# Moving the last residual block of a decoder layer from the mixing stage into the output projection

## The edit

The mixing of half 1 keeps seven of the eight residual blocks of half 0. The eighth one is loaded by GpSimd in the output projection of half 1, behind the load of the gain `gm`; VectorE forms its h at the first weight tile and its u2 at the second, ScalarE's part stands before its first square of the stage, and the stores go ahead of those of the first chunk. The transposes are issued at tiles 4 to 11, one per tile, where they were at 1, 3, 5, 7, 9, 11, 12 and 13.

```diff
-        hp0 = spread(2 * TB, KC - 3)
+        hp0 = spread(2 * TB - 2, KC - 3)
         hp0 += [range(0)] * (KC - len(hp0))
-        TURNS = (1, 3, 5, 7, 9, 11, 12, 13)
+        TURNS = (4, 5, 6, 7, 8, 9, 10, 11)
...
             if hf == 1:
                 for c in range(KC - 2, KC):
                     scalar_hpass(e, 0, hp0[c])
+                scalar_hpass(e, 0, [2 * TB - 1])
...
                     jw = vector_uses(e, jw)
+                    if s == 1 and n == 0 and g == 0:
+                        vector_h(e, 0, TB - 1)
+                    elif s == 1 and n == 0 and g == 1:
+                        vector_u2(e, 0, TB - 1)
...
             e.dma_start(out=gm[s][:, :], in_=grow[1 if s < 2 else 3]).then_inc(s_gm[s], 16)
+            if s == 1:
+                pool_hload(e, 0, TB - 1)
+                pool_hstore(e, 0, TB - 1)
+                pool_u2store(e, 0, TB - 1)
             for n in range(nchunks):
```

## What the kernel has to compute

```python
proj = rms_norm(x, g1) @ w_in                 # q, k, v of two branches, forget logits, two gates
o_sb, o_fx = stick_breaking(...), forgetting(...)          # 8 heads of 128 each
merged = sigmoid(g_sb) * (o_sb @ w_branch_sb) + sigmoid(g_fx) * (o_fx @ w_branch_fox)
mix = merged @ w_out
h = x + rms_norm(mix, g_mix_post)
u2 = rms_norm(h, g_ffn_pre)
out = h + rms_norm((silu(u2 @ w_gate) * (u2 @ w_up)) @ w_down, g_ffn_post)
```

## The kernel as it stood

| what | value |
|---|---|
| median of 3 runs | 3653.42 us (3652.65 to 3672.68) |
| profiled execution: time, span of its slowest core | 3665.2 us, 3663.6 us |
| spans of its 8 cores | 3626.8 to 3663.6 us |
| TensorE busy | 3539.7 us (97% of the span) |
| VectorE, ScalarE, GpSimd busy | 61%, 39%, 9% |
| mean granted TensorE clock of the slowest core | 0.991 |
| output projection of half 1, TensorE | 1827.6 to 1946.1 us of the span |

### One profiled run, no edit

One profiled execution on the slowest core, in us unless ns is written; L12 is line 12 of the kernel. 1 busy time (PEld: TensorE's weight loads), 2 busy tenths in 40 slices (PEclk: granted clock), 3 DMA queues, 4 the chain that ended last, 5 costly groups with the idle time before them and its releaser, 6 DMA issues.

```text
span 3663.6 us, 59625 instructions; the slowest of 8 cores (3626.8 to 3663.6 us)
## 1 busy us (share of the span) xinstructions
PE 3539.7 (97%) x20420; PEld 1766.9 (48%) x20420; DVE 2221.6 (61%) x2230; ACT 1437.0 (39%) x2238; POOL 339.1 (9%) x467
## 2 busy tenths in 40 slices
PE   6999999999989999999999999999999999999999
PEld 6556555665634444444444444444444444444444
DVE  5788889788763333244437788873325777775233
ACT  5666767787861111122114444530102333342001
POOL 1000000000011111221210000000100000000001
PEclk9999999999999999999999999999999999999999
DMA  8566665887886347867796766655675677666568
GB/s 259 124 145 140 131 131 136 163 167 152 165 189 207 138 151 228 264 228 260 247 251 204 257 241 240 231 178 213 199 210 155 232 241 239 208 184 220 179 222 276
DMA packets 447733, 733.23 MB, mean 200 GB/s; under 512 B 335936, under 2 KB 336320, under 8 KB 400464
## 3 DMA queue, kind: packets, MB, share of 16 engines
q1 hardware_dynamic: 405392, 509.12, 49.0%
q0 software_dynamic: 40896, 216.10, 18.3%
q10 hardware_dynamic: 1152, 4.19, 0.3%
HBM read 567.77 MB, written 81.85 MB: 177 GB/s over the span
## 4 chain that ended last, share of the span: by engine, by line
PE 71%; DVE 11%; DMA 11%; issue 5%; ACT 2%; DVEq 0%; SPq 0%; POOL 0%; ACTq 0%; POOLq 0%
PE ps L829 19%; PE ps L890 18%; PE ps L798 9%; PE ps L737 8%; DVE Pr L1289 6%; PE ps L771 5%; DMA wsh<-wfg_t 3%; PE ps L732 3%; DMA wsh<-wfu_t 3%; PE ps L701 2%; PE ps L900 2%; PE ps L679 2%; DVE comb L1432 2%; DMA WT<-W 1%; DMA xb<-x 1%
## 5 line engine op out<-in xcount | busy, mean ns | idle before, releaser
L890 PE MATMUL ps<-u2T,comb 128*128 128x512 bf16 x2816 | 657.2, 380 | 23.9 <-ACT ps L1135 15.7
L1210 DVE CAST wbf<-wst 128x2048 bf16<-128x2048 f32 x250 | 318.8, 1291 | 449.1 <-PE ps L829 343.6
L1432 DVE TENSOR_TENSOR comb<-wsh,wsh 128x1024 bf16<-128x1024 f32 x440 | 519.9, 1217 | 77.3 <-DMA wsh<-wfg_t 26.7
L829 PE MATMUL ps<-wbf,aT 128*128 128x512 bf16 x2464 | 532.1, 379 | 0.0
L890 PE MATMUL ps<-ysum,comb 128*128 128x512 bf16 x2112 | 501.7, 381 | 3.1 <-DVE ps L1448 3.0
L737 PE MATMUL ps<-uT,wbf 128*128 128x512 bf16 x2112 | 496.7, 380 | 5.1 <-ACT sg L981 5.0
L890 PEld LDWEIGHTS ps<-u2T,comb 128*128 128x128 bf16 x2816 | 274.6, 98 | 363.2 <-issue 37.4
L798 PE MATMUL ps<-uT,wbf 128*128 128x512 bf16 x1856 | 404.8, 379 | 0.3 <-ACT sg L1046 0.3
L829 PEld LDWEIGHTS ps<-wbf,aT 128*128 128x128 bf16 x2464 | 241.1, 98 | 290.7
L1090 ACT ACTIVATE junk<-ps 128x512 bf16<-128x512 f32 x120 | 71.7, 597 | 688.2 <-DVE ost L1394 686.3
L1289 DVE TENSOR_TENSOR_SCAN Pr<-kp 128x2047 bf16<-128x2047 f32 (+15 forms) x128 | 309.8, 2421 | 43.6 <-ACT kp L1009 34.9
(11 more groups left out here) (133 smaller groups left out, 3440.5 us busy)
## 6 DMA issues: line engine op xcount, KB each, us to landing
wsh<-wfg_t SPq DMA_DIRECT2D x176, 512.0 KB, 7.2
wsh<-wfu_t SPq DMA_DIRECT2D x176, 512.0 KB, 7.3
wst<-wfd_t SPq DMA_DIRECT2D x88, 1024.0 KB, 6.7
wst<-wg_t SPq DMA_DIRECT2D x56, 1024.0 KB, 7.7
wst<-wqkv_t POOLq DMA_DIRECT2D x42, 1024.0 KB, 6.7
wst<-wo_t SPq DMA_DIRECT2D x32, 1024.0 KB, 7.2
wst<-wb_t SPq DMA_DIRECT2D x30, 1024.0 KB, 8.4
xs<-x SPq DMA_DIRECT2D x16, 1024.0 KB, 12.0
```

The lines of the kernel that those rows point to most:

```text
L829: ins = e.matmul(out=banks[tb], lhsT=lhs, rhs=w[:, k * 512:(k + 1) * 512], start=(g == 0 and k == 0), stop=(g == ng - 1 and k == 3))
L890: ins = e.matmul(out=banks[bank], lhsT=w[:, k, :], rhs=YS[t][:, k, :], start=(t in (M5, M4) and k == 0), stop=(k == 7), skip_group_check=True)
L1210: e.tensor_copy(out=flat(bf_tile(j)), in_=flat(stage(j))).then_inc(s_cast, 1)
L1432: e.tensor_tensor(out=flat(comb_tile(hf, q)), in0=flat(a), in1=flat(b), op=op).then_inc(s_cd, 1)
```

## On the chip

New time over old: 1.0043, so close to no change.

The change made the kernel slower: 3679.27 us median of 12 runs against 3662.53 us for the kernel before in the same series; the ratio of the two is 1.0043, 95% interval 1.0024 to 1.0061, or about 16 us (0.0043 x 3662.53). Three of the 12 runs of before and four of the 12 of after fell in a slower state of the chip, in which the cores of one die show a lower granted clock; ratios and means of cores are of the other runs, and the stage times of the run with the transposes alone, profiled in that state, are of its undisturbed die, on which before took 338.8 and 116.1 us. The kernel before had taken 3653.42 us in the three runs that the forecast started from, 9 us less than in this series.

The account below looks back on a forecast made before the run. TensorE was taken to set the time: 8 to 9 us gained in mixing, 4 to 12 lost to a new wait, transposes even, sum about zero (minus 5 to plus 5). Predicted 3652 us, range 3640 to 3666.

Parts of the forecast that it names:

- The gain in the mixing stage: Mixing stage of half 1: with one block less, TensorE's 6.84 us wait should go, giving back 8 to 9 us.
- The first eviction: Output projection: the late block's work brings VectorE to its first eviction about 26 to 34 us after the start, before 21.9.
- The new wait: Output projection, second column chunk: TensorE waits for banks evicted late, so 4 to 12 us come back.
- The first evictions, free of transposes, gain as much: Output projection, first evictions: no transposes beside them, gaining the 1 to 2 us that packed transposes cost the stores.
- The packed transposes: Output projection: eight transposes in eight successive tiles cost the stores perhaps another 1 to 2 us.
- The late landing of the block's loads: Output projection: loads issued behind the gain's; three MB instead of one land some 15 to 23 us after the start.

## Review

### Why the prediction was wrong: the gain was one core's, and the loss was counted without its tail

The main cause of the slowdown is that the transfers of the moved residual block were asked for only at the start of the output projection. VectorE then stood waiting for them in front of its first evictions, and the banks came back too late for the second chunk. With the loads alone put back into the mixing stage, and everything else of the change kept, the projection of half 1 went from 131.3 to 121.7 us (116.6 before the change), TensorE's wait for the first chunk's banks from 7.4 us to none, and the mean of the cores from 9.7 us above the kernel before to 2.1 us below it.

- **The gain in the mixing stage, forecast at 8 to 9 us: too large.** The forecast was that one block less would end TensorE's wait there, of 6.84 us. The mechanism was right: the wait of the branch products behind the residual block vanished, and the mixing stage now takes 331.5 us on all eight cores but one at 331.7. But the size was read from the profile's one core, the slowest, whose mixing had taken 340.5 us; on that core the gain was indeed 9.0 us. On the eight cores it had taken 333.2 to 341.4, 336.2 in the mean, so that the gain was 4.7 us in the mean, and on four of them 2 or 3.
- **The first eviction, forecast at 26 to 34 us into the projection behind the late block's work: right.** It came at 26.7 to 29.1 us, on the eight cores, where it had been at 21.9.
- **The new wait, forecast at 4 to 12 us: right as a wait, too small as a cost.** TensorE waited 7.4 us for the first chunk's banks, but its second chunk ended 10.4 us later than before, counted from the stage's start (first eviction of the second chunk at 60.3 instead of 49.9 us, means of the cores). The rest, some 3 us, is slow matmuls after the wait. The prediction had put about 2 us for those on the side of the gain and nothing on the side of the loss.
- **"The first evictions, free of transposes, gain as much": wrong.** The forecast set 1 to 2 us gained there against 1 to 2 lost by packing the transposes. The waits of the first chunk's evictions for their stores went up from 3.4 to 9.0 us. Five evictions now start at once and fill all five output buffers in 3 us, and the sixth waits for a store to land. It isn't the block's own 1.5 MB of stores ahead in the queue: with them behind the chunk's stores the wait was still 7.5 us. Nor is it the late bunch alone: with the transposes back in their old places the evictions came as late and as bunched and waited 4.8 us. What goes with the wait is the sync queue's traffic in the 11 us from the first eviction: 2.1 to 2.2 MB, two weight tiles, in every kernel that waited 7.5 us or more, and 1.3 MB or less in those that waited under 5. So the late evictions meet weight loads that the early ones did not; that this makes the stores late is argued, and no run moved the weight loads alone.
- **The packed transposes, forecast at 1 to 2 us: too small, but second in rank.** After the first chunk the projection lost another 4.3 us (14.7 - 10.4). The transposes moved without the block cost 3.9 us of the projection (116.1 to 120.0, on one die), and the kernel's time was 0.9997 of before (0.9971 to 1.0024). The block moved without them cost 13.1 us of it.

So the step that failed is the sum, by the size of two of its terms. It set the gain of a core that had nearly the most to gain against a loss that every core pays, and counted that loss without the slow matmuls and most of what the transposes cost: 4.7 us of gain, 10.4 of loss by the late first chunk and 4.3 after it are the +10.0 us found, where "about zero" was forecast. On the one core that the forecast was read from the two did come out even: mixing 9.0 us shorter, projection 10.1 longer (118.5 to 128.6). The time, 3679.27 us, came out above the forecast's upper end of 3666. Part of that distance is not the change's: the forecast started from 3653.42 us, and from there the measured ratio gives 3669 (1.0043 x 3653.42).

What is left open: the ratio, taken on the slowest core, speaks of about 16 us and the mean of the cores of 9.7. They have different bases. The core mean of the kernel before is of later series, and in the first of them its slowest core took 3666.6 us in the mean, where it took 3661.3 in the series of the result; against the later runs the slowest core of the kernel after is 11.9 us behind (3678.5 - 3666.6). So the gap may be mostly a drift between the series, which no run settles. And beyond the two stages, from the first matmul of the feed-forward on, the profiled execution of after took 6.4 us longer than that of before (1721.4 and 1715.0, means of the cores); with one profiled execution of each that can't be put down to the change.

The slow matmuls can be seen. These windows are of the slowest core of the kernel after (stretch, length, busy time and count of TensorE, weight loads, VectorE, ScalarE and GpSimd, then the granted clock, the transfer engines' share and GB/s):

```profile
1845.00:1850.00 5.00, 0.00 (x1) 0.03 (x1) 0.69 (x1) 0.69 (x2) 0.45 (x1) 0.93 1.09 267
1850.00:1855.00 5.00, 4.51 (x11) 1.36 (x12) 3.50 (x4) 1.38 (x4) 1.17 (x3) 0.50 0.72 225
1855.00:1860.00 5.00, 5.00 (x22) 2.07 (x21) 1.46 (x2) 0.00 (x0) 0.00 (x0) 0.89 1.03 212
```

After the wait of 5.34 us the granted clock stood at 0.50, the lower of its two levels (1.2 GHz), and 11 matmuls ran in the next 5 us where 22 ran in the 5 us behind them, at a mean clock of 0.89. The Trainium skill, "TensorE: Matmul & The Clock Gate", "Part 1: The HAM clock gate", says that the gate knows only half and full rate and falls to half when the array has been idle; this trace agrees.

The late landing of the block's loads was foreseen in size (15 to 23 us after the stage's start forecast, 15.9 measured on the slowest core). The Trainium skill, "DMA: Bandwidth & Descriptors", section "Where 436 GB/s comes from", puts the memory side of one core at about 358 GB/s; by that figure the gain and the block, 3 MB, would take 8.8 us, an estimate. The trace has 11.8 us from the first of the three issues to the sum that waits for them (1815.55 to 1827.35), with weight loads under way at the same time. Neither figure lets loads issued 4 us into the stage be summed, normalised and multiplied ahead of an eviction at 21.9 us: from the sum's start to the first eviction VectorE's chain took another 11.1 us (1827.35 to 1838.48).

### What to carry to other kernels

When work is moved in front of a stage's first evictions, ask first for its transfers well ahead of the stage: here the same computation cost some 10 us (mean of the cores) or nothing that the timing can tell, by where its two loads were issued. Size a gain on all cores, and not on the one that the page shows: a wait of 6.84 us on the slowest core was 1.6 us on another. A wait of TensorE costs its idle time and then the matmuls at the lower clock behind it; count both, on the side of the loss as well.

### What the runs showed of the hardware

Transposes slow the ordinary stores beside them more than plain copies of the same bytes do. With the eight transposes of 512 KB the 256 KB stores of the second and third chunk took 9.8 and 10.7 us to land (medians, in the mean of the eight cores); with plain copies in their place 7.9 and 8.1, and TensorE's wait for the third chunk's banks fell from 3.9 to 1.4 us. Packing the transposes didn't make them land later: the median took 12.2 us both in the kernel before and in the kernel after (mean of the cores).

How long a store takes varies widely within one projection. These are the issues of the stores of one chunk on the slowest core of the kernel after (count, KB each, median us to landing), first of the third chunk, with two transposes issued in the same 20 us, then of the last one, with none:

```profile
mixs<-ost POOLq DMA_DIRECT2D x8, 256.0 KB, 14.5
```

```profile
mixs<-ost POOLq DMA_DIRECT2D x8, 256.0 KB, 3.9
```

The rate over the two stretches was about the same (193 GB/s in 1904 to 1924 us of the span, 191 in 1944 to 1955), but the first had the transfer engines busy all the time (share 1.19) and the second had not (0.55). The last stretch had no weight load under way either, so this pair alone doesn't tell transposes from weight loads.

The slowest core of a run is a poor witness of a difference of 10 us: the mean span of the eight cores varied by 3.0 us (standard deviation, eight runs of the kernel after), while the time of the slowest core varied by 6.4 us, by the same measure, and ran from 3671.3 to 3693.0 us in the same runs.
